# A decoder layer with 32 experts: the order of gathers and scatters in GpSimd's queue, and a router fed by the unnormalized residual

**Profile.** The page is one execution under the profiler, slowest core; times in us unless marked ns, Lnnn a source line. Parts: engine busy times, 40 slices in busy tenths (PEclk is TensorE's granted clock), DMA queues, the critical chain, the costliest instruction groups (busy, mean ns, idle before and its releaser), DMA issues.

```text
span 1455.4 us, 17952 instructions
## 1 busy us (share of the span) xinstructions
PE 1276.7 (88%) x6113; PEld 1047.5 (72%) x6113; DVE 883.2 (61%) x1001; ACT 712.7 (49%) x833; POOL 204.9 (14%) x211
## 2 busy tenths in 40 slices
PE   7999999999999999997298898898888898898880
PEld 6877777788878787886276676776677676676660
DVE  5454445665344444555388777786776776776742
ACT  4443333532333333322276676676666676676532
POOL 3200000000000000033300221221121121121103
PEclk9999999999999999998599999999999999999985
DMA  8241103535142525445479978988988988988816
GB/s 298 102 166 66 64 34 124 175 121 189 58 166 87 174 94 209 145 147 215 180 257 335 316 285 330 333 303 319 338 302 303 336 283 316 338 295 310 312 24 239
DMA packets 86511, 316.19 MB, mean 217 GB/s; under 512 B 12624, under 2 KB 13824, under 8 KB 70048
## 3 DMA queue, kind: packets, MB, share of 16 engines
q1 hardware_dynamic: 75424, 295.28, 55.3%
q0 software_dynamic: 10720, 19.82, 5.5%
q10 hardware_dynamic: 288, 0.07, 0.0%
HBM read 282.32 MB, written 49.56 MB: 228 GB/s over the span
## 4 chain that ended last, share of the span: by engine, by line
PE 64%; DMA 22%; POOL 4%; issue 4%; ACT 3%; POOLq 1%; DVE 1%; DVEq 0%; ACTq 0%; SPq 0%
DMA xgt<-h_d,xgt 21%; PE pA L441 17%; PE pA L443 17%; PE pA L442 17%; POOL acc_d L771 3%; PE pX L1689 3%; ACT xgt L1004 2%; PE pA L1508 2%; PE pX L1524 2%; PE p L1515 1%; PE p L1599 1%; PE pX L1590 1%; PE p L1636 1%; DMA raw<-in_w_in_dram 1%; PE p L1630 1%
## 5 line engine op out<-in xcount | busy, mean ns | idle before, releaser
L441 PE MATMUL pA<-whi,sth 128*128 128x512 f32 (+1 forms) x1152 | 465.8, 404 | 16.4 <-issue 7.0
L443 PE MATMUL pA<-whi,stl 128*128 128x512 f32 (+1 forms) x1152 | 445.5, 387 | 0.0
L442 PE MATMUL pA<-wlo,sth 128*128 128x512 f32 (+1 forms) x1152 | 444.3, 386 | 0.0
L429 DVE TENSOR_TENSOR wlo<-raw,whi 128x2048 fp32r<-128x2048 f32 x120 | 273.7, 2291 | 86.0 <-ACT whi L422 85.9
L441 PEld LDWEIGHTS pA<-whi,sth 128*128 128x128 f32 x1152 | 218.1, 189 | 63.3 <-issue 20.6
L442 PEld LDWEIGHTS pA<-wlo,sth 128*128 128x128 f32 x1152 | 218.3, 190 | 44.7 <-issue 5.7
L443 PEld LDWEIGHTS pA<-whi,stl 128*128 128x128 f32 x1152 | 217.8, 189 | 45.2
L422 ACT ACTIVATE whi<-raw 128x2048 fp32r<-128x2048 f32 x120 | 229.0, 1916 | 25.3 <-PE pA L443 22.6
L429 DVE TENSOR_TENSOR wlo<-arena,whi 128x2048 fp32r<-128x2048 f32 x95 | 217.1, 2289 | 22.3 <-ACT whi L422 22.2
L422 ACT ACTIVATE whi<-arena 128x2048 fp32r<-128x2048 f32 x95 | 182.3, 1919 | 11.7 <-PE pA L443 11.6
L441 PE MATMUL pA<-whi,bth 128*128 128x512 f32 x384 | 165.9, 432 | 7.4 <-DVE btl L1362 5.6
(11 more groups left out here) (187 smaller groups left out, 1177.0 us busy)
## 6 DMA issues: line engine op xcount, KB each, us to landing
arena<-in_expert_w_gate_dram SPq DMA_DIRECT2D x62, 1024.0 KB, 8.6
raw<-in_expert_w_down_dram SPq DMA_DIRECT2D x62, 1024.0 KB, 7.8
raw<-in_expert_w_up_dram SPq DMA_DIRECT2D x33, 1024.0 KB, 4.9
arena<-in_expert_w_up_dram SPq DMA_DIRECT2D x31, 1024.0 KB, 8.5
raw<-in_w_in_dram SPq DMA_DIRECT2D x15, 1024.0 KB, 8.7
arena<-in_x_dram SPq DMA_DIRECT2D x8, 512.0 KB, 3.9
z_d<-arena SPq DMA_DIRECT2D x8, 512.0 KB, 2.7
arena<-ao_d SPq DMA_DIRECT2D x16, 256.0 KB, 2.7
```

Source lines behind the costliest of these rows:

```text
L429: nc.vector.tensor_sub(wlo[:, base % SPLIT_SLOTS, :], raw_slots[slot], whi[:, base % SPLIT_SLOTS, :].bitcast(F32)).then_inc(lo_conv, 1)
L441: nc.tensor.matmul(out_ap, hi[:, k, :], wh, start=first, stop=False)
L442: nc.tensor.matmul(out_ap, hi[:, k, :], wl, start=False, stop=False)
L443: return nc.tensor.matmul(out_ap, lo[:, k, :], wh, start=False, stop=last)
```

**Starting point.**

| what | value |
|---|---|
| median of three runs | 1453.92 us |
| profiled execution | 1457.19 us, span 1455.4 us |
| mean granted TensorE clock | 0.946 |
| busy share of the span | PE 88%, DVE 61%, ACT 49%, POOL 14% |
| DMA over the span | 316.19 MB, mean 217 GB/s |
| costliest idle of PE | 101.5 us before the transposes of L1689, ended by the gather |

**Computes.**

```python
# x: (1, 1024, 1024) fp32
h = rms_norm(x, norm1_g);  proj = h @ w_in
a = sliding_window_sink_attention(q, k, v, sinks) @ w_attn_branch
g = chunked_spatial_gating(gelu(z), ...) @ w_gmlp_branch
x = x + (sigmoid(ga) * a + sigmoid(gg) * g) @ w_out
# hierarchical MoE on t = rms_norm(x, norm2_g), 1024 tokens
g_logits = t @ wg + bg                       # 4 groups, top 1
e_logits = t @ we + be                       # 8 experts in a group, top 2
weights = g_w * softmax(top_logit)
hid = silu(xs @ w_gate[e]) * (xs @ w_up[e])  # 32 experts, 1024 -> 512
ys = (hid @ w_down[e]) * ws                  # 512 -> 1024
x = x + scatter_add(ys)
out = rms_norm(x, final_norm_g)
```

**Patch.** POOL issues the gather of expert m and then the scatter of expert m-4 (m-2 before); the last four scatters come after the loop. The router multiplies the transposed residual x2 instead of h2: its weights are first multiplied by the second norm's gain, and each token's reciprocal root is applied to the logits. Ranks are made two tiles back instead of three, placing and table writes follow one tile behind the choice, and the counting of full tiles moves behind expert 1. Slabs 25 to 27 are loaded after the third tile, slabs 28 to 32 in the last tile, slab 28 (expert 1's second gate slab) is split before the expert loop, and the loads of expert 2 and later wait until the first gather has landed.

```diff
 # SP
                 if last:
                     sp.wait_ge(mix_turned, 2 * TILES)
-                    load_slabs(28, 29)
+                    load_slabs(28, 29, 30)
+                    expert_load(1, (4, 5))
...
-            each_tile(stage_o, before_last=lambda: load_slabs(25, 26, 27))
+            each_tile(stage_o, [lambda: None, lambda: None, lambda: load_slabs(25, 26, 27)])
...
-            expert_load(1, range(3, 6))
+            sp.wait_ge(xs_in[0], 16)
             for e in range(2, NE):
                 expert_load(e, range(6))
 # POOL
             def norm2_root(pair, u, first, last):
                 t = 2 * pair + u
-                wait_apart(pool, sq2_done, t + 1, carry(0))
+                if t == 2:
+                    pool.wait_ge(table_set, 16)
+                if t >= 2:
+                    tell(t - 2)
+                if t >= 1:
+                    weights(t - 1)
+                wait(pool, log_read, t - 1)
+                wait(pool, sq2_done, t + 1)
                 inverse_root(meansq[:, u:u + 1], eps2_done, t + 1, rstd2[:, u:u + 1], rstd2_done)
-                if t >= 2:
-                    weights(t - 2)
-                if t == 3:
-                    pool.wait_ge(table_set, 16)
-                if t >= 3:
-                    tell(t - 3)
 
             each_tile(norm2_root)
-            weights(TILES - 2)
-            tell(TILES - 3)
+            tell(TILES - 2)
             weights(TILES - 1)
-            tell(TILES - 2)
             tell(TILES - 1)
...
             for m in range(2, NE):
                 gather(m)
-                scatter(m - 2, e_row[:, m - 2:m - 1])
-            scatter(NE - 2, e_row[:, NE - 2:NE - 1])
-            scatter(NE - 1, e_row[:, NE - 1:NE])
-
+                if m >= 4:
+                    scatter(m - 4, e_row[:, m - 4:m - 3])
             pool.wait_ge(over_listed, 1)
             n_over = pool.value_load(over_n[0:1, 0:1], min_val=0, max_val=MAX_OVER)
+            for m in range(NE - 4, NE):
+                scatter(m, e_row[:, m:m + 1])
 # ACT (h2T becomes x2T: copies of the transposed x2)
                 if not first:
-                    h2T(t - 1)
+                    x2T(t - 1)
+                if last:
+                    split_hi(act, 25)
+                if not first:
+                    router_exps(t - 1, 1 - u)
+                if last:
+                    split_hi(act, 26)
...
-                if t >= 2:
-                    router_exps(t - 2, u)
 # DVE
+            V.tensor_tensor(router_w[:, :, :], router_w[:, :, :], g2c[:].unsqueeze(2).broadcast_to([P, KT, LOGITS]),
+                            ALU.mult).then_inc(router_set, 1)
...
-                V.tensor_tensor(lg[:, u, :], p6[:, 0:LOGITS], router_b[:], ALU.add).then_inc(log_read, 1)
+                V.scalar_tensor_tensor(out=lg[:, u, :], in0=p6[:, 0:LOGITS], scalar=rstd2[:, u:u + 1], in1=router_b[:],
+                                       op0=ALU.mult, op1=ALU.add).then_inc(log_read, 1)
...
-                if t >= 3:
-                    place(t - 3)
+                if t >= 2:
+                    place(t - 2)
+                if last:
+                    split_lo(dve, 25)
+                if not first:
+                    keep_logits(t - 1, 1 - u)
+                    choose(t - 1, 1 - u)
+                if last:
+                    split_lo(dve, 26)
...
+                if last:
+                    place(t - 1)
 # PE (turn_h2 becomes turn_x2, which waits for x2)
+                        if h == 1 and c == 0 and not first:
+                            router(t - 1)
...
-                    if h == 0 and t >= 3:
+                    if h == 0 and t >= 2:
                         wait(pe, lo_half, half_no(6, t, 1) + 1)
-                        rank(t - 3)
+                        rank(t - 2)
...
-                if not first:
-                    router(t - 1)
-
+            pe.wait_ge(router_set, 1)
             each_tile(stage_o)
-            turn_h2(TILES - 1)
+            rank(TILES - 2)
+            turn_x2(TILES - 1)
             router(TILES - 1)
-            rank(TILES - 3)
-            rank(TILES - 2)
```

More of the change, by code:

```diff
@@ L226, in build @@
         g1 = sb("g1", [P, KT])
+        g2c = sb("g2c", [P, KT])
         bs = sb("bs", [P, GROUPS])
@@ L280, in build @@
         late = xgt[:, :, :].rearrange("p k t -> p (k t)")
-        o_h2T = area(late, 1024, KT, P)
+        o_x2T = area(late, 1024, KT, P)
         o_h2 = area(late, 2048, D)
@@ L352, in build @@
         ox_in = [sem("ox_in0"), sem("ox_in1")]
-        mix_turned, x2_done, sq2_done, eps2_done, rstd2_done, h2_done, h2_turned, h2T_done, log_done, log_read = (sem(n) for n in (
-            "mix_turned", "x2_done", "sq2_done", "eps2_done", "rstd2_done", "h2_done", "h2_turned", "h2T_done", "log_done", "log_read"))
+        mix_turned, x2_done, sq2_done, eps2_done, rstd2_done, h2_done, x2_turned, x2T_done, log_done, log_read = (sem(n) for n in (
+            "mix_turned", "x2_done", "sq2_done", "eps2_done", "rstd2_done", "h2_done", "x2_turned", "x2T_done", "log_done", "log_read"))
         acc_out, h2_out = sem("acc_out"), sem("h2_out")
@@ L358, in build @@
             "rows_done", "over_listed"))
-        table_clear, ranks_read = sem("table_clear"), sem("ranks_read")
+        table_clear, ranks_read, router_set = sem("table_clear"), sem("ranks_read"), sem("router_set")
         xs_in = [sem("xs_in0"), sem("xs_in1")]
@@ L600, in _, with expert_load @@
             load_ox(1, 1)
+            def expert_load(e, slabs_of):
+                for j in slabs_of:
+                    w = (expert_w_gate, expert_w_up, expert_w_down)[j // 2]
+                    load(expert(w, e - 1 if j > 3 else e, j % 2), expert_slab(e, j))
             def stage_o(pair, u, first, last):
@@ L669, in _ @@
             pool.dma_start(sinks[:], attn_sinks.broadcast_to([P, HEADS])).then_inc(small_in, 16)
-            for h in range(2):
-                pool.dma_start(router_w[:, 4 * h:4 * h + 4, 0:N_GRP], router_group_w[0].rearrange("(h p k) n -> h p k n", p=P, k=4)[h]).then_inc(small_in, 16)
-                pool.dma_start(router_w[:, 4 * h:4 * h + 4, GPAD:], router_expert_w[0].rearrange("(h p k) n -> h p k n", p=P, k=4)[h]).then_inc(small_in, 16)
+            pool.dma_start(router_w[:, :, 0:N_GRP], router_group_w[0].rearrange("(k p) n -> p k n", p=P)).then_inc(small_in, 16)
+            pool.dma_start(router_w[:, :, GPAD:], router_expert_w[0].rearrange("(k p) n -> p k n", p=P)).then_inc(small_in, 16)
+            pool.dma_start(g2c[:], norm2_g.rearrange("a (k p) -> p (a k)", p=P),
+                           allow_slow_non_contiguous=True).then_inc(small_in, 16)
             pool.dma_start(router_b[:, 0:N_GRP], router_group_b.broadcast_to([P, N_GRP])).then_inc(small_in, 16)
@@ L946, in _, with x2T @@
             split_hi(act, 22)
-            def h2T(t):
-                wait(act, h2_turned, t + 1)
+            def x2T(t):
+                wait(act, x2_turned, t + 1)
                 wait(act, log_done, t)
-                nc.scalar.copy(o_h2T[:, 0:4, :].rearrange("p k t -> p (k t)"), p6[:])
-                nc.scalar.copy(o_h2T[:, 4:8, :].rearrange("p k t -> p (k t)"), p7[:]).then_inc(h2T_done, 1)
+                nc.scalar.copy(o_x2T[:, 0:4, :].rearrange("p k t -> p (k t)"), p6[:])
+                nc.scalar.copy(o_x2T[:, 4:8, :].rearrange("p k t -> p (k t)"), p7[:]).then_inc(x2T_done, 1)
             def router_exps(t, u):
@@ L973, in stage_o @@
                 nc.scalar.activation(junk, o_x2, ACT.Square, scale=D ** -0.5, accum_out=meansq[:, u:u + 1]).then_inc(sq2_done, 1)
-                if t >= 2:
-                    router_exps(t - 2, u)
             each_tile(stage_o, [lambda: split_hi(act, 23), lambda: split_hi(act, 24)])
-            h2T(TILES - 1)
-            split_hi(act, 25)
-            router_exps(TILES - 2, 0)
+            x2T(TILES - 1)
+            split_hi(act, 27)
             router_exps(TILES - 1, 1)
-            split_hi(act, 26)
-            split_hi(act, 27)
+            split_hi(act, 28)
             def stage_xs(m, item=None):
@@ L1013, in step @@
                     split_hi(act, expert_slab(e, 5))
-                if e == 0:
-                    split_hi(act, expert_slab(1, 1))
-                elif e < NE - 1:
+                if 1 <= e < NE - 1:
                     split_hi(act, expert_slab(e + 1, 0))
@@ L1106, in _ @@
             over_tiles(dve, stage_a, [lambda: split_lo(dve, 3), lambda: split_lo(dve, 4)], lambda: split_lo(dve, 5))
-            dve.wait_ge(small_in, 16 * 8)
+            dve.wait_ge(small_in, 16 * 7)
             V.tensor_scalar(nsinks[:], sinks[:], -1.0, None, ALU.mult)
@@ L1297, in stage_o @@
                 wait(dve, acc_out, 16 * t)
+                wait(dve, x2_turned, t)
                 V.tensor_tensor(o_x2, pA[u][:, :, :].rearrange("p a n -> p (a n)"), o_x[u], ALU.add).then_inc(x2_done, 1)
-                if not first:
-                    keep_logits(t - 1, 1 - u)
                 if first:
```

(49 more changed lines are left out.)

**Predicted.** The prediction took a loop through POOL's queue to bound the expert stage, not TensorE. From 1453.9 us it took 60 us for the experts and 14 us for the router's tail, giving 1380 us, range 1350 to 1412.

**Effect.** Faster: a run takes 5.9% less time than it did.

The changed kernel takes 1365.06 us (median of four runs, 1363.86 to 1365.78) against 1451.43 us for the kernel before, measured beside it: a ratio of 0.941, 95% interval 0.937 to 0.944. That is 86 us less. The profiled execution has a span of 1364.0 us against 1455.4; that of before took 1457.19 us, more than any of its timed runs, so the traces differ by 91.4 us where the medians differ by 86.

The account below looks back on a forecast made before the run.

Parts of the forecast that it names:

- GpSimd's queue bound every expert: Expert stage: gather m+1 stands behind scatter m-2 in POOL's queue, a loop of 22.7 us; the gather's 10 us leave the path.
- The idle time was only part of it: Expert stage, TensorE: 80 us idle and a granted clock of 0.95 both count in the 22.25 us per expert.
- figure for TensorE alone: Expert stage: without idle time and at full clock, TensorE would take about 18.4 us per expert against 22.25.
- the weight stream becomes the limit: Expert stage after the change: DMA goes from share 0.88 at 315 GB/s to about 358 GB/s, 19.6 us per expert.
- expert term: Expert stage: 20.3 us per expert against 22.25, so 1.95 us less on each of 31 experts, 60 us.
- allowance of 0.7 us for gaps in the stream: Expert stage: 20.3 us per expert expected instead of the full stream's 19.6, as no stream runs without gaps.
- The router's tail: Last residual to first gather, 32 us: norm work, two tiles' ranks and table writes, and a shorter gather save 14 us.
- The held loads: First gather after the router: holding loads may shorten its 7.73 us by 2 or 3 us.
- The way to the other side: Expert stage: late slabs stop TensorE, its clock falls, 23.2 us per expert, about 1469 us; chance 0.03 of over 1% slower.

**Why the prediction was right, and what it had wrong inside.**

**The main cause, that GpSimd's queue bound every expert: right.** The main cause of the gain is that a gather no longer stands in GpSimd's queue behind the scatter of an output that is not made yet. The prediction said that the gather of expert m+1 stood behind the scatter of expert m-2, which waits for that expert's output, so that output, gather, transposes and down product formed a loop of 22.7 us in the turn that it read. With the new order alone (each gather is followed by the scatter of four experts back, two before), and nothing else of the change, the kernel took 1367.6 us; with all of the change but that order it took 1445.3 us, beside 1453.3 us for the kernel before. So the order of two instructions in GpSimd's loop is 80 us (beside the rest of the change) to 86 us (alone) of the kernel, and the rest of the change 2.5 to 8 us. TensorE's waits for gathers, 77.8 us in 28 pieces, are gone.

**The idle time was only part of it: right.** The prediction took the low clock into the sum. An expert went from 21.73 to 18.78 us. Before, TensorE was idle about 2.8 us per expert (80.3 us over 28.7 experts). After 18 of the 28 waits the granted clock was at its lower level for some 3 us, and matmuls ran 0.43 us apart where later ones ran 0.23 us apart; after the other ten it stayed at full. Here is the chain before, from a gather's landing on:

```profile
931.97 10.69 DMA xgt<-h_d,xgt
...
942.70 1.97 PE pX L1689 x8
944.67 0.43 PE pA L441
...
945.52 0.43 PE pA L443
945.95 0.29 PE pA L441
946.25 0.23 PE pA L442
```

The granted clock of that stage was 0.95 and is 1.00; the clock is at either 1.2 or 2.4 GHz, so a mean 0.05 short of full means about 1.1 of 21.73 us per expert lost. Idle time of 2.8 and clock of 1.1 us make most of the step from 21.73 to 17.73 us, which is what the first experts after show (764.33, 782.06, 799.80). The prediction's figure for TensorE alone, 18.4 us, was 0.7 us too high. The Trainium skill, "TensorE: Matmul & The Clock Gate", section "HAM oscillation — how this bites in real kernels", describes waits for DMA that drop the clock to half and cost time again after the wait has ended; by this trace that holds after 18 of the 28 waits: 0.43 against 0.23 us.

The length of one wait did not decide it. Here are two of the gathers' transposes before, with the wait ahead of each in brackets, and the four microseconds from each on (granted clock third from the end):

```profile
812.51 1.70 PE L1689 MATMUL pX<-con,xgt 128*128 128x128 f32 x8 [1.97 <-DMA xgt<-h_d,xgt]
...
1050.19 1.09 PE L1689 MATMUL pX<-con,xgt 128*128 128x128 f32 x8 [3.72 <-DMA xgt<-h_d,xgt]
```

```profile
812.51:816.51 4.00, 4.00 (x15) 3.46 (x16) 1.50 (x2) 2.25 (x3) 0.00 (x0) 0.57 0.99 391
1050.19:1054.19 4.00, 4.00 (x22) 3.46 (x23) 1.23 (x1) 2.87 (x4) 0.00 (x0) 1.00 0.96 399
```

After the wait of 1.97 us the clock was low, and after that of 3.72 us it was not.

**That the weight stream becomes the limit: right.** With half of each down slab's load left out from the third expert's loads on, and every compute instruction kept, experts stayed 17.73 us apart to the end and the kernel took 1340.6 us; with all loads they are 19.05 us apart once the slabs in hand are used up, after seven experts. At 361 GB/s these 19.05 us are 6.9 MB. From a share of 0.88 at 315 GB/s the prediction worked out 358 GB/s for a full stream, and 361 to 365 were reached. That half-load run moved 328 GB/s at a share of 0.95, which by the same working would give only 345, so the close hit owes something to luck. The run also does not tell the rate of the stream from the number of slots that its loads go through, but the changed kernel's loads land 14.3 us after issue where they took 4.8 to 8.6 before (medians), as one would expect of a full stream. The Trainium skill, "DMA: Bandwidth & Descriptors", section "Where 436 GB/s comes from", puts the HBM limit of one core at about 358 GB/s; the trace shows 361 and 365 GB/s, slightly more, and the measurement decides.

**The size of the expert term: off.** It took 22.25 us for an expert before and 20.3 us after, 1.95 us less on 31 experts, so 60 us; measured are 21.73 and 18.78 us, 2.95 us less over 29 intervals, so 86 us. The term that was mis-sized most is the allowance of 0.7 us for gaps in the stream. No run shows such gaps: the stream runs at a DMA share of 0.98. That is 20 us over 29 intervals. The second is that the first seven intervals after average 17.93 us and not 19.05, some 8 us in all. By an estimate they live off the slabs in hand: at their pace an expert's 6.85 MB would need 382 GB/s, and the DMA engines moved 370. Counting 31 experts where 29 intervals changed takes 4 us back. The window of 623 us held 28.7 experts and not 28, so the bytes per expert were 6.85 MB and not 7.0; this put both figures about 0.5 us too high and nearly cancels in their difference.

**The router's tail: wrong.** The prediction took 14 us from it (norm off the path 4, ranks and table writes out of the tail 6 to 8, a shorter gather 2 to 3). The first gather starts 0.9 us later than before (709.35 against 708.41). The shortening of the work behind the last residual did come. From the add of the last residual to the first gather were 32.2 us before and are 22.5 us after. The add itself came 10.7 us later, at 686.88 instead of 676.19 us. The step that failed is that the prediction counted only what leaves the tail and put at nothing what the change adds ahead of it. Two such costs ate the gain. The view of one line's instructions for the adds of the eight residuals, before and after (the end of the line says when the first and the last of them start):

```profile
L1298 DVE TENSOR_TENSOR xgt<-pA,xgt x8: 1214/1216/1224, 576.2 to 676.2; 128x1024 f32<-128x1024 f32 x8
```

```profile
L1312 DVE TENSOR_TENSOR xgt<-pA,xgt x8: 1214/1214/1215, 581.4 to 686.9; 128x1024 f32<-128x1024 f32 x8
```

Of the 10.7 us, 5.3 are there at the first residual. The new wait of TensorE for the scaled router weights stands ahead of the whole output stage, and the scaling stands behind a slab's split in VectorE's queue:

```profile
563.80 2.29 DVE wlo L430
566.09 0.45 DVE router_w L1250
```

With only this wait moved, to the first router product, the first residual was added at 575.74 us and the kernel took 1361.4 us instead of 1365.1. The other 5.4 us arise mostly in the last tile, where VectorE chooses the experts of the tile before, waits for ScalarE, splits a slab and only then adds the residual. The timeline of VectorE after (start, us, instruction, idle time before it):

```profile
684.67 2.29 DVE L430 TENSOR_TENSOR wlo<-raw,whi 128x2048 fp32r<-128x2048 f32 x1 [1.69 <-ACT whi L423]
686.88 1.22 DVE L1312 TENSOR_TENSOR xgt<-pA,xgt 128x1024 f32<-128x1024 f32 x1
```

With that split moved behind the residual, beside the moved wait, the last add came at 677.50 us and the first gather at 701.67, 4.9 and 3.1 us earlier than with the moved wait alone. The kernel took 1359.7 us, which the spread of the runs does not tell from 1361.4.

**The held loads: about right in size.** The prediction took 2 to 3 us from holding later loads back until the first gather has landed. That gather landed after 4.01 to 4.56 us in the six kernels that do so, and after 7.73 and 8.33 us in the two that do not. The stretch of that gather, 709.40 to 713.30 us, before and after, shows what else was moving (the last two figures are DMA share and GB/s):

```profile
709.40:713.30 3.90, 0.00 (x0) 0.00 (x0) 0.00 (x0) 0.00 (x0) 1.69 (x3) 0.50 1.01 397
```

```profile
709.40:713.30 3.90, 0.00 (x0) 0.00 (x0) 0.00 (x0) 0.00 (x0) 2.62 (x3) 0.50 0.29 82
```

The Trainium skill, "DMA: Bandwidth & Descriptors", section "Issuing engines are not separate DMA queues", says that transfers from all issuing engines run on the same 16 DMA engines and interleave; these numbers agree. What the hold alone brings to the kernel's time was not tried.

**So the total came close by two errors that partly cancel, which is luck.** The forecast was 1380 us with a range of 1350 to 1412, and 1365 us was measured. The expert term was 26 us too small, and of the tail's 14 us only about 3 came (the gather's shorter landing, less its 0.9 us later start).

**The way to the other side**, late slabs that stop TensorE and lower its clock, did half happen: slabs are late and TensorE waits about 0.9 us per expert, at most 2.4 us at a time, but the granted clock stayed at 1.00. The waits end when VectorE has made the low part of the gathered rows, which stands in its queue behind the split of a late slab. Before, the clock fell after a wait of only 1.97 us, so the length of the waits alone does not explain that it held here; the reason stays open.

**What to carry to other kernels.**

When the same short wait comes back once per iteration, follow it to the queue that issued the late transfer: if an instruction ahead of it there waits for a later result, the loop is closed by program order and not by data or buffers. Here the two row buffers stayed as they were, and moving each scatter two experts further back in the queue freed 86 us. The Trainium skill, "Perfetto Trace Analysis", section "Identifying Performance Opportunities", says that consistent bubbles can mean too little SBUF or PSUM; here 28 bubbles of 1.7 to 4.0 us had another cause, program order in one queue, and the chain of waits named it.

Price the next limit before the change, from the rate at the DMA engines and the bytes of one iteration, counted by events and not by the length of a window. And charge what a change adds to an in-order engine ahead of the path: a wait put before a stage, or a split put before the add that everything waits for, took back the 10 us by which the tail had become shorter.

**What the runs showed of the hardware that was not expected.**

The DMA share is a poor measure of room. At shares of 0.88, 0.95 and 0.98 the engines moved 315, 328 and 361 GB/s, and the share of 0.95, in the run with half of each down slab's load left out, went with a stream that was not the limit.

The time from issue to landing of a 1 MB slab went from 4.8 to 8.6 us to 14.3 us (medians of the expert stage) while the bytes per second rose. Most of the longer time is probably queueing behind the slabs ahead. That fits the run with half of the down loads, where whole slabs landed after 6.8 to 8.3 us, but was not tried by itself.

Whether the clock fell after a wait did not follow from its length: low after 1.97 us, full after 3.72 us.

With the scatter of three experts back behind each gather, which shows no wait for a gather either, the kernel took 1370.9 us, 5.8 us more than with that of four, in runs that were not side by side. The traces show a pace of 18.90 against 18.78 us per expert for it, and the cause of that stays open.
